# Tile-wise release ahead of two output projections, half tiles in the last inverse level, and another layout and queue for the bias rows

**Profile.** How to read it: one execution, slowest core, us unless ns; L and a number is a source line. 1 busy time by engine, 2 the same in 40 slices (tenths; PEclk the granted TensorE clock), 3 DMA queues, 4 the chain that set the end, 5 groups by cost and what they waited for, 6 DMA issues and landing times.

```text
span 1965.0 us, 26055 instructions
## 1 busy us (share of the span) xinstructions
PE 1866.8 (95%) x10310; PEld 1487.0 (76%) x10310; DVE 1066.9 (54%) x1779; ACT 712.8 (36%) x1293; POOL 140.9 (7%) x49
## 2 busy tenths in 40 slices
PE   7989999999998999999999879999998989999998
PEld 5778788888886888888787757337885778888786
DVE  4648656586545644545443535652515288777434
ACT  4543534435435312121234413663404342222333
POOL 0032313323000000000000000000000000000000
PEclk9989989799999999999999989999999999999998
DMA  5412122121142233323223371003422213232321
GB/s 178 77 43 62 49 65 65 39 66 49 45 140 75 86 97 95 100 92 103 90 90 96 82 127 44 1 1 87 149 86 86 65 65 107 91 101 85 106 72 59
DMA packets 179265, 157.85 MB, mean 80 GB/s; under 512 B 32427, under 2 KB 175336, under 8 KB 179136
## 3 DMA queue, kind: packets, MB, share of 16 engines
q1 hardware_dynamic: 170241, 155.41, 26.3%
q0 software_dynamic: 224, 0.58, 0.5%
q10 hardware_dynamic: 8704, 0.53, 0.3%
HBM read 152.77 MB, written 3.73 MB: 80 GB/s over the span
## 4 chain that ended last, share of the span: by engine, by line
PE 85%; DVE 8%; ACT 3%; issue 2%; SPq 1%; DMA 1%; DVEq 0%; ACTq 0%
PE bank L708 13%; PE bank L710 13%; PE bank L709 13%; PE bank L783 5%; PE bank L784 5%; PE bank L785 5%; PE bank L851 4%; PE bank L852 4%; PE bank L853 4%; PE bank L700 4%; PE bank L1218 2%; PE bank L977 1%; PE bank L956 1%; PE bank L968 1%; SPq L493 1%
## 5 line engine op out<-in xcount | busy, mean ns | idle before, releaser
L1344 ACT ACTIVATE w_hi<-ring 128x2048 fp32r<-128x2048 f32 x125 | 239.1, 1912 | 576.3 <-PE bank L710 389.3
L708 PE MATMUL bank<-h_hi,w_hi 128*128 128x512 f32 x1056 | 415.1, 393 | 15.8 <-DVE w_lo L1898 12.6
L709 PE MATMUL bank<-h_lo,w_hi 128*128 128x512 f32 x1056 | 412.7, 391 | 0.0
L710 PE MATMUL bank<-h_hi,w_lo 128*128 128x512 f32 x1056 | 412.7, 391 | 0.0
L1898 DVE TENSOR_TENSOR w_lo<-ring,w_hi 128x2048 fp32r<-128x2048 f32 x102 | 233.5, 2289 | 296.8 <-ACT w_hi L1344 296.7
L708 PEld LDWEIGHTS bank<-h_hi,w_hi 128*128 128x128 f32 x1056 | 199.6, 189 | 62.1 <-DVE w_lo L1898 13.2
L709 PEld LDWEIGHTS bank<-h_lo,w_hi 128*128 128x128 f32 x1056 | 199.6, 189 | 41.5 <-issue 0.2
L710 PEld LDWEIGHTS bank<-h_hi,w_lo 128*128 128x128 f32 x1056 | 199.4, 189 | 41.8
L2586 POOL TENSOR_TENSOR w_lo<-ring,w_hi 128x2048 fp32r<-128x2048 f32 x23 | 105.3, 4577 | 1312.3 <-ACT w_hi L1344 1217.4
L783 PE MATMUL bank<-h_hi,w_hi 128*128 128x512 f32 x432 | 171.0, 396 | 6.3 <-DVE h_lo L1905 5.6
L784 PE MATMUL bank<-h_lo,w_hi 128*128 128x512 f32 x432 | 169.1, 391 | 0.0
(11 more groups left out here) (396 smaller groups left out, 2527.4 us busy)
## 6 DMA issues: line engine op xcount, KB each, us to landing
ring<-in_sc_w_in SPq DMA_DIRECT2D x32, 1024.0 KB, 5.6
ring<-in_gdn_w_in SPq DMA_DIRECT2D x24, 1024.0 KB, 5.3
ring<-in_w_up SPq DMA_DIRECT2D x22, 1024.0 KB, 5.1
ring<-in_gdn_w_out SPq DMA_DIRECT2D x8, 1024.0 KB, 5.2
ring<-in_sc_w_out SPq DMA_DIRECT2D x8, 1024.0 KB, 5.1
ring<-in_w_down SPq DMA_DIRECT2D x8, 1024.0 KB, 5.2
ring<-in_w_in SPq DMA_DIRECT2D x4, 1024.0 KB, 6.2
ring<-in_w_mk SPq DMA_DIRECT2D x4, 1024.0 KB, 5.5
```

Of the source, the lines that this page charges most:

```text
L708: pe.matmul(o, a_hi(k), b_hi(k), start=(k == 0), stop=False)
L709: pe.matmul(o, a_hi(k), b_lo(k), start=False, stop=False)
L710: mm = pe.matmul(o, a_lo(k), b_hi(k), start=False, stop=(k == KD - 1))
L1344: act.activation(w_hi[:, plan[n]["pair"], :], ring[:, n % 2, :], ACT.Copy).then_inc(w_hi_ready, 1)
```

**Old kernel.**

| what | value |
| --- | --- |
| time, three runs | 1960.9 us (1955.77 to 1966.81) |
| profiled execution | 1966.74 us, span 1965.0 us |
| TensorE busy | 1866.8 us, 95% of the span |
| VectorE, ScalarE, GpSimd busy | 1066.9, 712.8, 140.9 us |
| chain that ended last | PE 85%, DVE 8%, ACT 3% |
| mean granted TensorE clock | 0.961 of full speed |
| granted clock, 1142 to 1145 us | 1.00 |
| granted clock, 1157 to 1160 us | 0.50 |
| granted clock, 1163 to 1166 us | 1.00 |
| DMA share of the 16 engines, 1120 to 1140 us | 0.84, at 120 GB/s |

**Task.**

```python
x = x + rms_norm(gated_deltanet_mixer(rms_norm(x), ...))     # needs a triangular inverse per head and 128-token chunk
x = x + rms_norm(short_conv_mixer(rms_norm(x), sc_w_in, sc_conv_w, sc_w_out))   # 2048 hidden columns
x = x + rms_norm(mixer_2(rms_norm(x)) @ w_out)               # sparse attention with a relative bias, pooling, gating
x = x + rms_norm(memory_attention(rms_norm(x), mem))
x = x + rms_norm(conv_ffn(rms_norm(x), w_up, conv_w, w_down))  # 2816 hidden columns, twice
# relative bias: logits[h, t, s] += rel_bias[bucket(t - s), h]; the compressed branch adds the same at block ends
```

**Modification.** Three parts. First, in the last chunk of the short-convolution layer and of the feed-forward layer each input tile is signalled (`tile_used`) when its three matmuls are done; ScalarE writes the projection's high parts tile by tile on that signal, and VectorE does the first three low parts before it reads the last chunk's bank instead of after. The last pass of both TensorE loops is unrolled for that. Second, in the last inverse level (`lv == 2`) every 64x64 product becomes two with half of the output rows, and the factors of heads 2 and 3 alternate with the updates of heads 0 and 1. Third, the 16 copies of bias rows leave SyncE's queue for GpSimd's, start when the first and the second hidden product are done, and each takes every fourth or eighth partition in place of 8 or 16 neighbours.

```diff
+        level_tiles = [[(slice(r, r + 32),) * 3 for r in range(0, P, 32)],
+                       [(slice(r, r + 32), slice(r + 32, r + 64), slice(r + 32, r + 64)) for r in (0, 64)],
+                       [(slice(0, 64), slice(64, P), slice(r, r + 32)) for r in (64, 96)]]
...
-            sp.wait_ge(table_stored, 32)
-            for a in range(2):
-                for c0 in range(0, NC, 8):
-                    n = min(8, NC - c0)
-                    sp.dma_start(bias_cmp_T[a][c0:c0 + n, :, :],
-                                 bass.AP(tensor=cmp_copies.tensor, offset=480 - 16 * c0 + 4 * a * 8 * CMP_L,
-                                         ap=[[CMP_L - 16, n], [8 * CMP_L, 4], [1, S]])).then_inc(bias_in, 16)
             load_w1(1)
-            for p0 in range(0, P, 16):
-                sp.dma_start(bias_row[p0:p0 + 16], bass.AP(tensor=row_copies.tensor, offset=P - 1 - p0,
-                                                           ap=[[ROW_L - 1, 16], [16 * ROW_L, ATT_H], [1, S]])).then_inc(bias_in, 16)
...
-            def product3(o, a_hi, a_lo, b_hi, b_lo):
+            def product3(o, a_hi, a_lo, b_hi, b_lo, release=False):
...
+                    if release and k < KD - 1:
+                        mm.then_inc(tile_used, 1)
...
+                    def factor(h, ts):
...
+                        for t in ts:
+                            for lo, hi, m in level_tiles[lv]:
+                                c, d = slice(t + lo.start, t + lo.stop), slice(t + m.start, t + m.stop)
+                                mm = pe.matmul(psum[4 + h][m, c], A[lo, d], Y[lo, c], start=True, stop=True)
...
+                        factor(0, chunks)
+                        factor(1, chunks)
+                        for h in range(2):
+                            for t in chunks:
+                                factor(h + 2, [t])
+                                update(h, [t])
+                        update(2, chunks)
+                        update(3, chunks)
...
+            def first_tiles(first, tiles, source, ready):
+
+                for k in tiles:
+                    if k < KD - 1:
+                        st["used"] += 1
+                        act.wait_ge(tile_used, st["used"])
+                    else:
+                        act.wait_ge(chunk_done, plan[first - 1]["end"])
+                    out_high(k, source[:, k, :], ready, k + 1)
...
-                        dve.wait_ge(chunk_done, FF0 + 4 * jj + 2 * v + s + 1)
-                        dve.tensor_tensor(ff_raw[:, 2 * v + s, :], psum[(FF0 + 2 * v + s) % 4][:, :], rs[:, :], ALU.mult).then_inc(dve_out, 1)
-                        dve.wait_ge(dve_out, up_taken + 4 * jj + 2 * v + s + 1)
                         if last and v + s == 2:
                             split_lo(FOUT)
                             for k in range(3):
                                 out_low(k, ff_hid[:, k, :])
+                        dve.wait_ge(chunk_done, FF0 + 4 * jj + 2 * v + s + 1)
+                        dve.tensor_tensor(ff_raw[:, 2 * v + s, :], psum[(FF0 + 2 * v + s) % 4][:, :], rs[:, :], ALU.mult).then_inc(dve_out, 1)
+                        dve.wait_ge(dve_out, up_taken + 4 * jj + 2 * v + s + 1)
...
-            for n in (SC0, MIX0, FF1):
-                split_lo(n)
+            split_lo(SC0)
+            split_lo(MIX0)
+            pool.wait_ge(table_stored, 32)
+            pool.wait_ge(hid_done, 1)
+            for a in range(2):
+                for c0 in range(4):
+                    n = len(range(c0, NC, 4))
+                    pool.dma_start(bias_cmp_T[a][c0:NC:4, :, :],
+                                   bass.AP(tensor=cmp_copies.tensor, offset=480 - 16 * c0 + 4 * a * 8 * CMP_L,
+                                           ap=[[CMP_L - 64, n], [8 * CMP_L, 4], [1, S]])).then_inc(bias_in, 16)
+            pool.wait_ge(hid_done, 2)
+            for p0 in range(8):
+                pool.dma_start(bias_row[p0:P:8], bass.AP(tensor=row_copies.tensor, offset=P - 1 - p0,
+                                                         ap=[[ROW_L - 8, 16], [16 * ROW_L, ATT_H], [1, S]])).then_inc(bias_in, 16)
+            split_lo(FF1)
```

More of the change, by code:

```diff
@@ L710, in product3, with chunk3 @@
                     mm = pe.matmul(o, a_lo(k), b_hi(k), start=False, stop=(k == KD - 1))
+                    if release and k < KD - 1:
+                        mm.then_inc(tile_used, 1)
                 return mm
-            def chunk3(slot, c, at=None):
+            def chunk3(slot, c, at=None, release=False):
                 b = take_bank(at)
@@ L717, in chunk3 @@
                          lambda k: w_lo[:, slot, k * 256 + c:k * 256 + c + P],
-                         lambda k: h_hi[:, k, :], lambda k: h_lo[:, k, :]).then_inc(chunk_done, 1)
+                         lambda k: h_hi[:, k, :], lambda k: h_lo[:, k, :], release).then_inc(chunk_done, 1)
             def rows3(t, w, n, c=0):
@@ L957, in _ @@
                         mm.then_inc(xt_done, 1)
[L958 to L978, removed]
+                    def factor(h, ts):
+                        if ts[0] == 0:
+                            pe.wait_ge(xt_ready, n0 + h + 1)
+                            if lv == 0:
+                                pe.wait_ge(level_ready, 4 * g + h + 1)
+                        A, Y = level_A[h] if lv == 0 else A_T[:, h, :], turned_Y(g, h)
+                        for t in ts:
+                            for lo, hi, m in level_tiles[lv]:
+                                c, d = slice(t + lo.start, t + lo.stop), slice(t + m.start, t + m.stop)
+                                mm = pe.matmul(psum[4 + h][m, c], A[lo, d], Y[lo, c], start=True, stop=True)
+                        if ts[-1] == S - P:
+                            mm.then_inc(p_done, 1)
@@ new lines, in update @@
+                    def update(h, ts):
+                        if ts[0] == 0:
+                            pe.wait_ge(p_ready, n0 + h + 1)
+                        for t in ts:
+                            for lo, hi, m in level_tiles[lv]:
+                                m = slice(m.start - hi.start + lo.start, m.stop - hi.start + lo.start)
+                                c, d = slice(t + m.start, t + m.stop), slice(t + hi.start, t + hi.stop)
+                                mm = pe.matmul(psum[4 + h][m, d], level_P(h)[hi, c], Y_T[hi, h, d], start=True, stop=True)
+                        if ts[-1] == S - P:
+                            mm.then_inc(py_done, 1)
@@ new lines, in _ @@
+                    chunks = range(0, S, P)
+                    if lv < 2:
+                        for h in range(HG):
+                            factor(h, chunks)
+                        for h in range(HG):
+                            update(h, chunks)
+                    else:
[7 more added lines that the diff above has]
+                        update(3, chunks)
@@ L1054, in _, with sc_chunks @@
             sc_out_count = taken(plan[SC0 - 1]["end"])[1] - 1
-            for i in passes(pe, SC // 256 - 1):
+            def sc_chunks(i, last=False):
                 for n in range(8):
@@ L1058, in _ @@
                         pe.wait_ge(split_ready, plan[SC0]["splits"] + 4 * i + 4 + n // 2)
-                    chunk3(n // 2 % 2, P * (n % 2), at=(sc_out_count + 8 * i + n + 5, n % 4))
+                    chunk3(n // 2 % 2, P * (n % 2), at=(sc_out_count + 8 * i + n + 5, n % 4), release=last and n == 7)
+            for i in passes(pe, SC // 256 - 2):
+                sc_chunks(i)
+            sc_chunks(SC // 256 - 2, last=True)
             st["chunk"] += 56
@@ L1307, in _, with up_chunks @@
             up_out_count = taken(FF0)[1] - 1
-            for jj in passes(pe, FK // 2 - 1):
+            def up_chunks(jj, last=False):
                 for v in range(2):
@@ L1311, in _ @@
                     for s in range(2):
-                        chunk3(v, P * s, at=(up_out_count + 4 * jj + 2 * v + s + 1, (FF0 + 2 * v + s) % 4))
+                        chunk3(v, P * s, at=(up_out_count + 4 * jj + 2 * v + s + 1, (FF0 + 2 * v + s) % 4), release=last and v + s == 2)
+            for jj in passes(pe, FK // 2 - 2):
+                up_chunks(jj)
+            up_chunks(FK // 2 - 2, last=True)
             st["chunk"] += 2 * FK - 4
@@ L1633, in sc_pass @@
                     split_hi(SOUT)
-                    act.wait_ge(chunk_done, plan[SOUT - 1]["end"])
-                    for k in range(3):
-                        out_high(k, sc_out[:, k, :], sc_used, k + 1)
+                    first_tiles(SOUT, range(3), sc_out, sc_used)
                 for n in range(2):
@@ L1647, in _ @@
             st["chunk"] += 64
-            for k in range(3, KD):
-                out_high(k, sc_out[:, k, :], sc_used, k + 1)
+            first_tiles(SOUT, range(3, KD), sc_out, sc_used)
             for q in range(1, 5):
@@ L1868, in _ @@
             split_hi(FOUT)
-            act.wait_ge(chunk_done, plan[FOUT - 1]["end"])
-            for k in range(KD):
```

(8 more changed lines are left out.)

**Effect.** Faster: a run takes 0.69% less time than it did.

| what | before | after |
| --- | --- | --- |
| time, median of 6 runs each | 1962.52 us | 1950.57 us |
| lowest to highest | 1955.77 to 1966.81 us | 1944.71 to 1953.65 us |
| ratio, 95% interval | | 0.9931 (0.991 to 0.9953) |
| profiled execution, span | 1965.0 us | 1950.5 us |
| TensorE busy | 1866.8 us | 1861.8 us |

The change makes the kernel 0.7% faster: 13.5 us by the ratio, 12.0 us by the medians.

The account below looks back on a forecast made before the run. The prediction took TensorE to bound the kernel at all three places; 12 us for bias rows, 4 for output projections and 5 for the last inverse level sum to 21 us, giving 1940 us, range 1931 to 1953.

Parts of the forecast that it names:

- the three places that the change touches: Bias rows, output projections, last inverse level: TensorE, busy 95% of the span, adds its waits there almost one for one.
- net 12: Bias stage: moving the rows off SyncE's queue removes 12 us idle and about 2 us half speed, less 2 us.
- the 2 us: Bias stage: 2 us taken back because the 2 MB of bias rows start beside the following slab.
- Tile-wise release: Output projections: three tiles ready early remove most of 5.6 us of TensorE waits for low parts, net 4 us.
- less 1 for VectorE: Output projections: VectorE's convolution may still hold tile 3 for about 1 us.
- net 5: Last inverse level: alternating factors and updates saves up to 1.7 us in each of four groups; least sure term.
- The condition that half tiles overlap: Last inverse level: the saving needs the half tiles, twice as many, to run in pairs as the others do.
- The slower side, 1971 us: Half tiles don't overlap and the 12 us bias gain returns at the later wait; slower by over 0.5%: chance 0.04.
- Its second half: Bias stage: GpSimd's queue delivers bias rows or next slab so late that the 12 us return at the later wait.
- its first half: Last inverse level: half tiles of the same input rows don't overlap, adding 3.4 us per group, 14 in all.
- the bias term: Bias stage: taking the bias rows off the weight slabs' queue was to save net 12 us.

**Why the prediction was right in direction and range, and wrong in its terms.**

The main cause of the measured outcome is the new order of the last inverse level: put alone into the kernel before, it took 1950.73 us against 1963.83, a ratio of 0.9934 where the whole change has 0.9931; with the order changed and the tiles left whole the ratio was 0.9957. The prediction gave this part 5 us, called it the least sure, and gave the bias rows 12.

- *TensorE bounds the kernel at the three places that the change touches.* Held: what its waits and its pace gain or lose there comes out at the end, 14.4 us between the last matmuls of the two profiled executions. Its half-speed time fell from 151.7 us to 136.7 (127.3 with the last level alone).
- *Taking the bias rows off the weight queue removes 12 us of idle time and about 2 us of half speed; 2 us are given back at the next slab; net 12.* The removal held: the 12.6 us wait is gone, and up to the next slab the change's trace gains 14.5 us. The term that failed is the 2 us. A new wait of 3.8 us for the next slab, 1.5 us of half speed behind it and another wait of 1.6 us give back 7 us in the profiled execution, so that 7.5 us are left in this stage, and 5.7 us in the profile of the bias part alone. Over all runs less is left than can be told from none: the bias part alone had a ratio of 0.9991 (0.9974 to 1.0008), a gain of 1.8 us, by the interval at most 5.1, and without it the rest of the change had 0.9926. What was missed is that the engines take turns by record, so that rows of 4096 bytes a record starve a slab of 256 bytes a record (159 records in 2.5 us in place of 2400). With the rows held back until that slab was split, both new waits vanished, the stage kept the 14.5 us in that run's profile, and the ratio of the whole change was 0.9885.
- *Tile-wise release saves 5.6 us of waits, less 1 for VectorE.* The waits for low parts went. A new wait of 2.3 us for the last bank took some back, because VectorE reads it behind three low parts: 3.3 us saved in place of 4, about right. Part of that is lost again: 32 matmuls of the first hidden sum in the bias stage took 7.06 us in all four profiled kernels with the release, but 4.87 to 5.19 us in all four without it. The slow ones ran at half speed. That the release shifts the fall of the clock to there is inferred from this sorting; no run had the release alone. The change without its bias part and the last level alone differ by less than their intervals (0.9926 and 0.9934), so over all runs the release adds nothing that shows.
- *Alternating factors and updates saves up to 1.7 us in each of four groups, net 5.* The mechanism was right and the saving inside the levels too: at a granted clock of 0.50 the level took 5.10 us in place of 6.65, and 4.9 us were saved in the four levels of the change's profile (6.4 with the last level alone). The term was too small by what lies outside the levels: with the last level alone the median granted clock rose from 0.962 to 0.969, which is 27 us less of half speed in 1951 us (twice 0.007 times 1951 us), and the whole gain was 13.1 us. In the profiles, the first 515 us, which hold all four levels, had 41.0 to 64.9 us of half speed in the six kernels with the new order and 71.7 and 81.9 in the two without. At the end of the first layer the six were 6.4 to 15.3 us ahead of the kernel before; the bias part alone, without the new order, was 1.2 us behind it. Why the clock stays up longer is not settled, and it does not do so at one place: ahead of the third group's last level it rose (0.71 to 1.00 with the last level alone), ahead of the fourth group's it fell (1.00 to 0.90). Nor is all of the 13.1 us located: 3.6 of the 12.1 us between the two profiled executions lie behind the first layer, where the programs are the same.
- *The condition that half tiles overlap.* It held, but wasn't needed: with whole tiles in the new order the level took the same 5.10 us at the same clock. The Trainium skill, page "TensorEngine Tiling (Array Packing)", section "Tiling Modes", says that different tiles can load weights and multiply in parallel. The trace agrees: with whole tiles, and so unchanged work, the level took 5.10 us in place of 6.65.
- *The slower side, 1971 us.* Its second half, the bias gain coming back at a later wait, is much of what happened, as told above; its first half, half tiles that don't overlap and add 14 us, did not happen: the levels got shorter.

The sum was 21 us and 13.5 were measured: the bias term was far too large and the last level's too small. That the time still fell in the forecast range is in part luck, as the two errors pull opposite ways. What is not settled is the exact sum. By the parts timed alone or in pairs the terms would be 13.1 for the last level, about 1.5 for the release and 1.8 for the bias rows, 16 us; the intervals, 3 to 5 us wide to either side, cover the difference.

**What to carry to other kernels.**

Before a large load is moved to another queue, ask which small-packet load will run beside it and who needs that first: count records, not bytes, since the engines take turns (here 127 records of 4096 bytes to 159 of 256); hold the load back until the urgent one has landed. Products that use different rows and columns of the TensorE array should alternate in program order (here 5.10 us in place of 6.65 for 64 instructions), and what that gains can be more than the stretch itself saves (13.1 us against 6.4 in its levels), as the granted clock of the work around it can change too. Where a part's saved wait lay at half speed, time the part alone: the profile of one execution credited the bias rows with about 7.5 us that the medians didn't show.

**What the runs showed of the hardware.**

The layout of a load went with its rate, the queue with its record size: rows into 16 neighbouring partitions moved at 122 to 125 GB/s in either queue, into every eighth partition at 208 GB/s; SyncE's queue used records of 2048 bytes for the rows, GpSimd's of 4096. The layout is the partitions that one copy writes; the shift between the table rows that it reads changes along with it, by 1 or by 8 elements, and no run has one without the other. And the granted clock differs between executions of one kernel: the ten runs of the bias part alone had 0.957 to 0.964 and took 1956.55 to 1965.83 us, the slowest of them at 0.960 and the fastest at 0.963.
